# Gates and branch products turned feature-major ahead of w_o, and VectorE's layer loop written out

## The edit

- Gate logits and branch products put features on the partitions: each step makes a tile of two blocks of 128 features by 256 tokens, with the weights as the stationary operand. The sum, `mergedT`, takes the place of `bt`.
- w_o is loaded with its rows in the order (k p) and multiplies `mergedT` as it stands; the 16 transposes and the four ScalarE copies are gone. For token half 0 the sum over k is taken in three parts, each after the merge step that it needs. The factor 0.5 moves into VectorE's addition to x.
- The first expert loads wait for the last merge step and no longer for the copies.
- VectorE's loop over the layers becomes a Python loop, so its program stands there twice; the other engines keep their loops.

```diff
     br = A.take(T, 512)
-    bt = A.take(T, 1024)
     aq = A.take(T, 768)
     yT = A.take(4, SEQ)
     tmpA = A.take(T, 512)
+    bt = A.take(T, 1024)
...
-    merged = scratch.take(T, D, at=9 * 1024)
+    mergedT = bt.rearrange("p t n -> p (t n)").rearrange("p (k n) -> p k n", k=KT)
...
-                src = one(a[name], L)[:, :, c0:c0 + n].rearrange("l (p k) n -> (l p) k n", k=kt)
+                src = one(a[name], L)[:, :, c0:c0 + n]
+                if name == "w_o":
+                    src = src.rearrange("l (k p) n -> p (l k) n", p=P)
+                else:
+                    src = src.rearrange("l (p k) n -> (l p) k n", k=kt)
...
-            sp.wait_ge(s_mT.sem, s_mT.at(L, 4))
+            sp.wait_ge(s_mg.sem, s_mg.at(L, 12))
...
-            def merge_gate(n, jg, t):
-
-                if t == 0:
+            def gate_product(j, i):
+
+                w = slot_view(j)
+                for b in range(2):
+                    c0 = (2 * i + b) * P
+                    for k in range(KT):
+                        last = mm(ps[:, i, b * SEQ:(b + 1) * SEQ], w[:, k, c0:c0 + P], hT[:, k, :],
+                                  start=(k == 0), stop=(k == KT - 1))
+                return last
+
+            def merge_gate(n, jg, i):
+
+                if i == 0:
                     need(jg)
                 if n:
-                    pe.wait_ge(s_mg.sem, s_mg.at(L, 4 * n + t - 1))
-                last = token_major(jg, t, t, 0, 512)
-                if t == T - 1:
+                    pe.wait_ge(s_mg.sem, s_mg.at(L, 4 * n + i - 1))
+                last = gate_product(jg, i)
+                if i == 1:
                     last.then_inc(s_static_used.sem, 1)
 
-            def branch_product(t, f, jg):
+            def branch_product(i, half, jg):
                 w = slot_view(jg + 1)
-                for k in range(4):
-                    last = mm(ps[:, 2 + t, :], yT[:, k, t * P:(t + 1) * P], w[:, k, f * 512:(f + 1) * 512],
-                              start=(k == 0), stop=(k == 3))
+                for b in range(2):
+                    c0 = (4 * half + 2 * i + b) * P
+                    for k in range(4):
+                        last = mm(ps[:, 2 + i, b * SEQ:(b + 1) * SEQ], w[:, k, c0:c0 + P], yT[:, k, :],
+                                  start=(k == 0), stop=(k == 3))
                 return last
...
-            for t in range(T):
-                pe.wait_ge(s_mg.sem, s_mg.at(L, 11 + t))
-                for q in range(2):
-                    for k in range(4):
-                        last = tr(ps[:, 4 + 2 * t + q, k * P:(k + 1) * P], merged[:, t, 4 * q + k:D:KT], ident)
-                    last.then_inc(s_mT_p.sem, 1)
             need(J_WO0)
             need(J_WO1)
-            for t in range(T):
-                pe.wait_ge(s_mT.sem, s_mT.at(L, 2 * t + 2))
+
+            def wo_product(t, f, bank, ks):
+
+                w = slot_view(J_WO0 + f)
+                for k in ks:
+                    last = mm(ps[:, bank, :], mergedT[:, k, t * P:(t + 1) * P], w[:, k, :],
+                              start=(k == 0), stop=(k == KT - 1))
+                return last
+
+            for ready, ks in ((10, range(4)), (11, range(4, 6)), (12, range(6, KT))):
+                pe.wait_ge(s_mg.sem, s_mg.at(L, ready))
                 for f in range(2):
-                    token_major(J_WO0 + f, t, 2 * f + t, 0, 512).then_inc((s_wo, s_static_used)[t].sem, 1)
-                    if t == 1 and f == 0:
-
-                        pe.wait_ge(s_x.sem, s_x.at(L, 1))
-                        transpose_tile(1, x_block, 0)
+                    last = wo_product(0, f, 4 + f, ks)
+                    if ready == 12:
+                        last.then_inc(s_wo.sem, 1)
+            wo_product(1, 0, 1, range(KT)).then_inc(s_static_used.sem, 1)
+
+            pe.wait_ge(s_x.sem, s_x.at(L, 1))
+            transpose_tile(1, x_block, 0)
+            wo_product(1, 1, 3, range(KT)).then_inc(s_static_used.sem, 1)
...
-            for q in range(4):
-                act.wait_ge(s_mT_p.sem, s_mT_p.at(L, q + 1))
-                t, half = divmod(q, 2)
-                fn(hT[:, 4 * half:4 * half + 4, t * P:(t + 1) * P],
-                   ps[:, 4 + q, :].rearrange("p (k n) -> p k n", k=4), ACT.Copy, scale=0.5).then_inc(s_mT.sem, 1)
...
-        with dve.Fori(0, L_N) as L:
+        for L in range(L_N):
...
-                dst = merged[:, t, f * 512:(f + 1) * 512]
+                dst = mergedT[:, 2 * (i % 4):2 * (i % 4) + 2, :].rearrange("p k n -> p (k n)")
...
-                    last = tt(x[:, t, f * 512:(f + 1) * 512], x[:, t, f * 512:(f + 1) * 512], ps[:, 2 * f + t, :],
-                              ALU.add)
+                    xs = x[:, t, f * 512:(f + 1) * 512]
+                    last = stt(out=xs, in0=ps[:, (4 + f, 1 + 2 * f)[t], :], scalar=0.5, in1=xs, op0=ALU.mult, op1=ALU.add)
```

More of the change, by code:

```diff
@@ L304, in _build @@
     selw = M.take(T, TILES, CAP)
-    selwT = M.take(SEQ)
     xgT = M.take(KT, P)
@@ L309, in _build @@
     hgT = M.take(FT, P)
+    selwT = M.take(SEQ)
+    pin = M.take(T, PLE)
     lg = M.take(T, 36)
@@ L335, in _build @@
     row_f = Q.take(64)
-    pin = M.take(T, PLE)
     hT_flat = hT.rearrange("p k n -> p (k n)")
@@ L482, in _build @@
     s_pv = signal("pv_products", T)
-    s_mT_p = signal("merged_transposed", 4)
-    s_mT = signal("merged_taken", 4)
     s_wo = signal("wo_products", 2)
@@ L1012, in merge_first @@
                 pe.wait_ge(s_yT.sem, s_yT.at(L, n + 1))
-                for t in range(T):
-                    branch_product(t, 0, jg).then_inc(s_gt_p.sem, 1)
+                for i in range(2):
+                    branch_product(i, 0, jg).then_inc(s_gt_p.sem, 1)
             def merge_second(n, jg):
@@ L1018, in merge_second @@
                 pe.wait_ge(s_mg.sem, s_mg.at(L, 4 * n + 1))
-                token_major(jg + 2, 0, 0, 0, 512)
+                gate_product(jg + 2, 0)
                 branch_product(0, 1, jg).then_inc(s_gt_p.sem, 1)
@@ L1023, in merge_second @@
                 branch_product(1, 1, jg).then_inc(s_static_used.sem, 1)
-                token_major(jg + 2, 1, 1, 0, 512).then_inc(s_static_used.sem, 1)
+                gate_product(jg + 2, 1).then_inc(s_static_used.sem, 1)
             merge_gate(0, J_GC0, 0)
@@ L1083, in _ @@
             merge_second(2, J_GA0)
-            for t in range(T):
-                pe.wait_ge(s_mg.sem, s_mg.at(L, 11 + t))
-                for q in range(2):
-                    for k in range(4):
-                        last = tr(ps[:, 4 + 2 * t + q, k * P:(k + 1) * P], merged[:, t, 4 * q + k:D:KT], ident)
-                    last.then_inc(s_mT_p.sem, 1)
             need(J_WO0)
             need(J_WO1)
-            for t in range(T):
-                pe.wait_ge(s_mT.sem, s_mT.at(L, 2 * t + 2))
-                for f in range(2):
-                    token_major(J_WO0 + f, t, 2 * f + t, 0, 512).then_inc((s_wo, s_static_used)[t].sem, 1)
-                    if t == 1 and f == 0:
-                        pe.wait_ge(s_x.sem, s_x.at(L, 1))
-                        transpose_tile(1, x_block, 0)
+            def wo_product(t, f, bank, ks):
[6 more added lines that the diff above has]
+                pe.wait_ge(s_mg.sem, s_mg.at(L, ready))
+                for f in range(2):
+                    last = wo_product(0, f, 4 + f, ks)
[5 more added lines that the diff above has]
+            wo_product(1, 1, 3, range(KT)).then_inc(s_static_used.sem, 1)
             need(J_ROUTER)
@@ L1764, in merge @@
             def merge(i):
-                f, t = (i % 4) // 2, i % 2
+                t = i % 2
                 e = tmpA[:, t, :]
                 dve.wait_ge(s_gt_e.sem, s_gt_e.at(L, i + 1))
-                dst = merged[:, t, f * 512:(f + 1) * 512]
+                dst = mergedT[:, 2 * (i % 4):2 * (i % 4) + 2, :].rearrange("p k n -> p (k n)")
                 if i < 4:
```

## What the kernel has to compute

```python
def hybrid_layer(x, ...):
    h = rmsnorm(x, attn_norm)
    (a_q, a_k, a_v, b_q, ..., c_g, gate_logits) = jnp.split(h @ w_in, IN_OFFSETS, axis=-1)
    y_a = sliding_window_sink_attention(...)            # (256, 512)
    y_b = gated_head_norm(gla_attention(...), ...)      # (256, 512)
    y_c = gated_head_norm(gated_delta_rule(...), ...)   # (256, 512)
    gates = jax.nn.sigmoid(gate_logits.reshape(B, S, N_BRANCH, D))
    merged = (gates[:, :, 0] * (y_a @ w_br_a) + gates[:, :, 1] * (y_b @ w_br_b)
              + gates[:, :, 2] * (y_c @ w_br_c))
    x = x + merged @ w_o
    x = x + hierarchical_moe(rmsnorm(x, ffn_norm), ...)  # 32 experts, top 2 of one group
    x = x + jax.nn.sigmoid(rmsnorm(x, ple_norm) @ w_ple_gate) * (p_i @ w_ple)
    return x
```

## Where the time went without the edit

| | |
|---|---|
| median of 3 runs | 1817.88 us (1816.4 to 1820.63) |
| profiled execution | 1817.57 us, span 1815.9 us |
| PE busy | 1453.6 us (80%), 7324 matmul instructions |
| DVE busy | 395.4 us (22%) |
| ACT busy | 219.2 us (12%) |
| chain that ended last | PE 55%, DMA 29%, SPq 10%, DVE 2%, issue 1%, ACT 1% |
| DMA moved, mean | 501.34 MB, 276 GB/s |
| w_o loads | x4, 2048.0 KB each, 8.1 us from issue to landing |

### Its profile

How to read it: one execution, slowest core, us unless ns; L and a number is a source line. 1 busy time by engine, 2 the same in 40 slices (tenths; PEclk the granted TensorE clock), 3 DMA queues, 4 the chain that set the end, 5 groups by cost and what they waited for, 6 DMA issues and landing times.

```text
span 1815.9 us, 18517 instructions
## 1 busy us (share of the span) xinstructions
PE 1453.6 (80%) x7324; PEld 735.8 (41%) x7325; DVE 395.4 (22%) x756; ACT 219.2 (12%) x419; POOL 36.2 (2%) x34
## 2 busy tenths in 40 slices
PE   7999999997656766676989999999977566665678
PEld 6667645552212221222476676454522122221223
DVE  3442514134000000000234324141430000000002
ACT  1222212110000000000212222111100000000001
POOL 0011000000000000000000110000000000000000
PEclk9999999999878887888989999999988788878889
DMA  7332033298999999999442320433899999999991
GB/s 251 117 139 93 1 139 139 96 376 350 420 421 421 421 421 421 421 421 400 138 153 93 139 93 4 143 132 126 346 394 420 421 421 421 421 421 421 421 403 42
DMA packets 98430, 501.34 MB, mean 276 GB/s; under 512 B 7746, under 2 KB 10308, under 8 KB 48068
## 3 DMA queue, kind: packets, MB, share of 16 engines
q1 hardware_dynamic: 98068, 498.79, 68.4%
q0 software_dynamic: 304, 1.76, 0.2%
HBM read 499.47 MB, written 1.05 MB: 276 GB/s over the span
## 4 chain that ended last, share of the span: by engine, by line
PE 55%; DMA 29%; SPq 10%; DVE 2%; issue 1%; ACT 1%; DVEq 0%; ACTq 0%
PE ps L683 24%; DMA work<-in_w_gate_e 10%; DMA work<-in_w_up_e 10%; SPq L587 10%; DMA work<-in_w_down_e 9%; PE ps L1145 6%; PE ps L704 5%; PE ps L1006 5%; PE ps L1183 2%; PE ps L837 1%; PE ps L1127 1%; PE ps L849 1%; PE ps L1133 1%; PE ps L853 1%; ACT work L1243 1%
## 5 line engine op out<-in xcount | busy, mean ns | idle before, releaser
L683 PE MATMUL ps<-ring,hT 128*128 128x512 f32 (+2 forms) x1088 | 443.5, 564 | 5.5 <-DVE hT L1547 5.5
L1145 PE MATMUL ps<-work 128*32 128x512 f32 x1536 | 261.1, 843 | 190.9 <-DMA work<-in_w_gate_e 95.4
L683 PEld LDWEIGHTS ps<-ring,hT 128*128 128x128 f32 x1088 | 200.6, 191 | 226.3 <-issue 222.3
L1243 ACT ACTIVATE work<-ps 128x512 f32<-128x512 f32 (+3 forms) x208 | 110.1, 554 | 1134.2 <-PE ps L1168 395.5
L1145 PEld LDWEIGHTS ps<-work 128*32 128x32 f32 x1536 | 60.4, 147 | 388.4 <-issue 160.3
L1554 DVE SCALAR_TENSOR_TENSOR work<-work,ps 128x512 f32<-128x512 f32 (+1 forms) x52 | 37.9, 728 | 620.6 <-ACT work L1243 620.6
L1145 PE MATMUL ps<-ring,work 128*32 128x512 f32 x512 | 86.5, 837 | 71.5 <-DMA ring<-in_w_gate_e 46.8
L1183 PE MATMUL ps<-work 128*32 128x512 f32 x768 | 99.1, 662 | 37.6 <-DMA work<-in_w_down_e 30.7
L1006 PE MATMUL ps<-ring,work 128*128 128x512 f32 x192 | 84.7, 594 | 2.9 <-ACT work L1243 2.9
L704 PE MATMUL ps<-hT,ring 128*128 128x256 f32 x384 | 83.7, 380 | 1.8 <-DVE hT L1547 1.8
L1145 PEld LDWEIGHTS ps<-ring,work 128*32 128x32 f32 x512 | 23.1, 147 | 134.9 <-issue 134.9
(11 more groups left out here) (267 smaller groups left out, 980.1 us busy)
## 6 DMA issues: line engine op xcount, KB each, us to landing
work<-in_w_gate_e SPq DMA_DIRECT2D x96, 1024.0 KB, 26.3
work<-in_w_up_e SPq DMA_DIRECT2D x96, 1024.0 KB, 26.7
work<-in_w_down_e SPq DMA_DIRECT2D x96, 1024.0 KB, 26.6
ring<-in_w_in SPq DMA_DIRECT2D x26, 2048.0 KB, 8.0
ring<-in_w_up_e SPq DMA_DIRECT2D x32, 1024.0 KB, 26.6
ring<-in_w_gate_e SPq DMA_DIRECT2D x32, 1024.0 KB, 25.2
ring<-in_w_down_e SPq DMA_DIRECT2D x32, 1024.0 KB, 27.1
ring<-in_w_o SPq DMA_DIRECT2D x4, 2048.0 KB, 8.1
```

The lines of the kernel that those rows point to most:

```text
L683: last = mm(ps[:, bank, at:at + n], hT[:, k, t * P:(t + 1) * P], w[:, k, c0:c0 + n], start=(k == 0), stop=(k == w.shape[1] - 1))
L1145: last = mm(ps[CAP * j:CAP * (j + 1), bank, :], xgT[:, 4 * c + k, CAP * j:CAP * (j + 1)], in_slot(n)[:, j, k, :], start=(c + k == 0), stop ...
L1243: return nc.scalar.activation(*args, **kw)
```

## A guess before measuring

Taking TensorE as the bound where the change acts, it summed 3.8 us (seam, two layers) and 4.0 us (VectorE's jump) to 7.8 us, a little more with cheaper waits: 1810 us, range 1804 to 1815, chance of faster 0.83.

## Measured

The kernel needs nearly the same time, 0.48% less.

| | before | after |
|---|---|---|
| median of 7 runs | 1818.29 us (1815.98 to 1821.84) | 1809.44 us (1806.81 to 1812.73) |
| profiled execution, span | 1817.57 us, 1815.9 us | 1809.44 us, 1807.7 us |

The ratio is 0.9952 with a 95% interval of 0.9941 to 0.9963: 8.85 us by the medians, 6.7 to 10.7 us by the interval.

The account below looks back on a forecast made before the run.

Parts of the forecast that it names:

- Cutting the products into 256 columns costs nothing: In TensorE's gate steps, 32 matmuls of 256 columns replace 16 of 512; equal columns cost equal time, so neutral.
- The seam gives 1.9 us per layer: Before w_o, 3.4 us of transposes and copies go, but TensorE waits some 1.5 us for w_o's second half.
- The expert phase moves earlier as a whole: The DMA-paced experts' first chunks are released by the chain before them, so the phase moves earlier: 3.8 us for two layers.
- The jump gives 4 us, once: Between the layers, VectorE written out has no jump back; its 5.40 us without a releaser lies on the path: 4 us.
- The other side: w_o's load lands several microseconds later and VectorE's longer program stalls for code: about 1824 us; chance of slower 0.05.
- The little more that cheaper waits on VectorE were to bring: In VectorE's written-out program, waits against constants may be cheaper, for a little more than the summed 7.8 us.

## Review

### Why the prediction was right, and which of its sizes were off

The kernel became 8.85 us faster (6.7 to 10.7 by the interval); 7.8 were forecast. **The main cause is that two waits left TensorE's path: the seam of transposes and copies ahead of w_o, 3.3 us in each layer and now 1.0 and 1.2, and VectorE's jump between the layers, which had held up the first work of layer two by 3.9 us.** With the feature-major half alone, VectorE's loop kept, the kernel took 1813.5 us beside 1818.3; with the loop written out alone it took 1815.9. The two sum to 7.2 us of the 8.85. In the pair of traces the two waits gave 8.4 us, the added instructions and the half clock took 3.8 back, and the other 3.6 of the 8.2 us came from terms that the forecast did not have.

- *Cutting the products into 256 columns costs nothing.* Nearly. 32 matmuls of 256 columns took 6.91 us where 16 of 512 took 6.87, about 2.5 ns for each instruction added. Over the merge that is 0.7 us in each layer, 1.4 us in all, which the sum had as zero. The rows of the kernel before had it already: 13.81 us for 64 matmuls of 256 columns is 6.905 us for 32, against 6.88 for 16 of 512.
- *The seam gives 1.9 us per layer, because TensorE then waits for the second half of w_o.* Right in kind, a little small: 2.3 and 2.1 us. The load was issued 0.16 us earlier and took 7.8 us in place of 8.1, so in layer one 1.0 us of waiting is left where 1.5 were expected.
- *The expert phase moves earlier as a whole, released by the merged sum, the end of w_o and the first expert product.* It does, but the first of these releases has little part in it. With the first expert loads held back by 12 us the first expert product stayed at 408.3 us (407.95 without the hold), and the kernel took 1813.7 us in place of 1809.4. Had the start of the loads set the phase, it would have been about 1831. The first expert product came 2.8 us earlier in layer one and the end of the rounds 2.9 us.
- *The jump gives 4 us, once.* The wait was read rightly: 3.94 us less from VectorE's last addition to the first products of layer two, and 5.01 us of unnamed standing again as soon as the loop was put back. But the step from there to the time failed: the first 128 products took 30.26 us in place of 27.89, at a granted clock of 0.50 (1.2 GHz) until about 918 us, so 2.4 of the 3.9 us were given back in this pair of traces. That is no fixed price of the shorter wait, as with VectorE's loop kept the same products of the feature-major kernel took 29.51 us. Measured by runs, writing the loop out was worth 2.4 us on the kernel before (not clear of nothing, -1.1 to 5.1), and 4.1 us on top of the feature-major half. The Trainium skill, "Runtime: NRT & Kernel Launch", section "Instruction fetch mechanics", states that a taken branch whose target lies outside the two pages held makes the engine fetch it by DMA before it can go on. The rows name no releaser, but the traces agree.
- *Other terms cancelled.* The two omissions (1.4 us of instructions, 2.4 us of clock) were made up for by terms that weren't forecast either: the expert rounds took 0.4 us less in the first layer and 2.3 us less in the second, and 0.8 us net came from two stretches before the first merge. A sum that hits to a microsecond owes part of that to chance.
- *The other side* did not happen: w_o in the new row order landed in 7.8 us (8.1 before), and the stages through which VectorE's longer program runs kept their lengths (170.06 and 170.07 us from the 128 products to the first gate step of layer two). The little more that cheaper waits on VectorE were to bring does not show there either.

What stays open is why the expert rounds of the second layer were 2.3 us shorter. Over the eight kernels traced this phase varied between 507.5 and 511.4 us, without an order that one could name, so the 2.3 us may be scatter.

### What to carry to other kernels

Look for the engine that stands at a loop's end with no releaser named, and ask whether the others wait for it there; if so, write out that engine's program alone, and check what the engine behind it does with its own jump: TensorE's was hidden only while VectorE's result came later than it. Where a product is transposed only to be multiplied again, make it with its features on the partitions from the start; streams of 256 columns hold the pace in f32 to within 0.6%, and the sum over k can begin on the blocks that are ready. Then look at the load that the earlier start will meet.

### What the runs showed of the hardware that was not expected

- Short stretches at the half clock come and go in code that the edits leave alone. The stage of the GDN scan took 50.0 us when the granted clock stayed at 1.00 and 53.2 to 53.3 us when it fell to 0.50 on the way (in layer one near 196 us); across the eight kernels traced the short form appeared in layer one of three and in layer two of two others. One such stretch is 3.2 us, more than a layer's seam, so a pair of profiles can't settle a difference of 3 us.
- The first 128 products of a layer vary too, 27.9 us in some traces and 29.5 to 30.3 in others. In layer one the long form goes with the short scan in each of the eight traces: 27.9 with 53.2 us in five, 29.5 with 50.0 in three. In the changed kernel it is the first 8 instructions that are slow there, 3.3 us from 16.7 to 20 us, half the later pace, though the granted clock reads 1.00. Why is open. In layer two the clock shows it. After the idle time between the layers the clock returned at about 919 us in the kernel before and 918 us after, though TensorE had resumed 6.8 us earlier; time won ahead of it came back at half pace. The Trainium skill, "TensorE: Matmul & The Clock Gate", Part 1 (The HAM clock gate), names an idle array as what puts the clock at 1.2 GHz. The granted clock agrees with that in the kernel after (0.93 over the idle 904 to 908 us, then 0.50); with most of the gap filled it still fell, at 912 us, after idle stretches of 1.6 and 0.3 us.
- Writing out TensorE's program as well made the kernel slower by 4.8 us against the changed one (1814.3 and 1809.4 us, medians of separate comparisons, 0.9974 and 0.9952 of the kernel before). The trace puts 5.2 us of the loss in the expert rounds, which range over 3.5 us between the other seven traces, and 1.0 us in the seams. It does not say why.
